# Order of the first loads, a split first weight chunk and six matmuls ahead of the first unit in a two-layer float32 kernel

## The chip, the cores and the metric

The kernel runs on one core of one Trainium2 chip. The metric is the device time of one execution in microseconds. Lower is better. All operands in memory are float32.

## The reference, cut to what matters

Two transformer layers over 256 tokens of width 1024 run one after the other. The change touches only the first microseconds of the first layer, whose mixer begins so:

```python
def hybrid_mixer(x, w_in, ml_conv_w, ml_conv_b, ml_i_bias, ml_f_bias, ...):
    proj = x @ w_in                                  # 256 x 1024 by 1024 x 2824
    ml_qk, ml_v, ml_o, ml_i, ml_f, sw_q, sw_k, sw_v = jnp.split(proj, IN_SPLITS, axis=-1)
    ml_qk = jax.nn.silu(causal_dwconv(ml_qk, ml_conv_w, ml_conv_b))   # 4 taps over time
    ml_q, ml_k = jnp.split(ml_qk, 2, axis=-1)
    h_ml = mlstm(ml_q, ml_k, ml_v, ml_o, ml_i + ml_i_bias, ml_f + ml_f_bias, ml_norm_g)
    h_sw = sliding_window_attention(..., rel_bias)   # logits + rel_bias[bucket of the distance]
    return jnp.concatenate([h_ml, h_sw], axis=-1) @ w_out
# then: layer norm, cross attention, layer norm, convolutional FFN, layer norm;
# the second layer scales and shifts by  mod = silu(c) @ mod_w + mod_b
```

## The kernel before, in words

Every large product is made of float32 halves. A value is rounded to a high half, ScalarE (ACT) writes it with a copy (line 1067 for weights, 1072 for inputs), and VectorE (DVE) writes the low half as value minus high half (line 1564). TensorE (PE) adds three matmuls for each product (`three`, line 505): high by high, low weight by high input, high weight by low input.

The weights are cut into chunks of 128 x 1024 float32 (512 KB; four row blocks of 128 by 256 columns, or two by 512). `weight_plan` writes down their order, and the queue of SP loads them in that order into six raw buffers (`NRAW`), waiting for the buffer's former chunk to be split. The high and low halves lie in four slots (`NHL`). The plan begins: chunk 0 and 1 (first unit, `qk 0`), 2 and 3 (`qk 1`), 4 (a row of `mod_w`, which DVE alone multiplies and sums, line 1581), 5 and 6 (`qk 2`), 7 (`mod_w`), 8 and 9 (`qk 3`), 10 (`mod_w`), 11 to 14 (`v`), 15 and 16 (`mod_w`), 17 and on (`o` and others). A unit is 256 output columns: two chunks, 48 matmuls.

ACT and DVE each follow one written order. `Ahead` (from its `take`) decides where the splits stand in it: a unit's `take` of a chunk first brings in chunks until three lie ahead. So DVE's order before the change is: low halves of the input pieces and of chunks 0, 1, 2; the small `w_if` (line 1622); chunk 3, row 4, chunk 5; the taps of the convolution of `qk 0` (line 1567, six instructions); the sum for the relative bias (`BGV`, line 1630); chunk 6, row 7, chunk 8; the taps of `qk 1`; then the gates (`if`, lines 1635 to 1647), a chain that goes to ACT and back; chunk 9, row 10, chunk 11; the taps of `qk 2`; and so on. ACT has the matching order; its silu of `c` (line 1095) stands after chunk 2.

PE's order (line 611) is: unit `qk 0`; one matmul for the relative bias (line 616); `qk 1`; the gates' 48 narrow matmuls (line 623); `qk 2`; `qk 3`; `v`; then the mLSTM with projections between its steps. PE has three banks for units in turn, so a unit waits for the bank's former user to be copied out: `qk 2` for the taps of `qk 0`, and the second half of `v` for the taps of `qk 2`.

Three queues issue loads. ACT's loads the input `X` in three pieces (256, 256, 512 KB). SP's loads chunks 0, 1, 2, then `vec`, `con` and `cb` (the row `c` repeated over 128 partitions), then chunk 3 and on. POOL's loads two small tables at once (`BOH`, `BNEG`, lines 2408 and 2409), and after `BGV` stores the bias table and reads it back skewed (line 2415) into `BI`, for which DVE first waits at line 1690, behind the copy at line 1679.

Of the kernel before, what the change touches and what calls it, by code (L numbers as in the profile page):

```python
# [321 lines left out]
def build(nc, A, out):  # L322
    with ExitStack() as ctx:
# [33 lines left out]
        w_hi = Signal(sem("weight_high_half"))  # L357
        w_lo = Signal(sem("weight_low_half"))
        raw_in = [dma_in(f"raw{i}_loaded") for i in range(NRAW)]
        x_in = [dma_in(f"x{i}_loaded") for i in range(3)]  # L360
        vec_in, con_in, c_in = dma_in("vectors_loaded"), dma_in("constants_loaded"), dma_in("c_loaded")
        buckets_in, masked_in = dma_in("buckets_loaded"), dma_in("masks_loaded")
        table_out, bias_in = dma_in("bias_table_stored"), dma_in("bias_rows_loaded")
# [120 lines left out]
        def slot_read(i):  # L484

            return (mm, 0) if before_in_slot[i] is None else mm.at(last_matmul(before_in_slot[i]))

        bank = {}

        def copied(name):  # L490
# [6 lines left out]
        def tensor(e):  # L497
# [4 lines left out]
            def mul(o, l, r, start=True, stop=True):  # L502
                return e.matmul(o, l, r, start=start, stop=stop, skip_group_check=True)  # L503

            def three(o, lh, ll, rh, rl, first, last, low=None):
                mul(o, lh, rh, start=first, stop=False)
                mul(o, ll, rh, start=False, stop=False)
                if low:
                    w.wait_ge(*low)
                return mul(o, lh, rl, start=False, stop=last)  # L510

            def columns(p):
# [9 lines left out]
            def units_g(keys, kt, x, outs=columns):  # L522
                bs = [lin.get(("unit", key), bank) for key in keys]
                oo = [outs(b) for b, _ in bs]
                for _, before in bs:
                    w.wait_ge(copied(before))
                for k0 in range(0, kt, HALF):
                    n = min(HALF, kt - k0)
                    for k in range(n):
                        kk = k0 + k  # L530
                        for key, parts in zip(keys, oo):
                            i = chunk[key, k0]
                            hi, lo = weight(i)
                            hx, lx = halves(x, kk)
                            w.wait_ge(w_hi.at(i), w_lo.at(i), hx)
                            if parts[0][1] is not None:
                                w.wait_ge(lx)
                            for j, (o, m, cs) in enumerate(parts):
                                first, last = kk == 0 and j == 0, kk == kt - 1
                                if m is None:  # L540
                                    t = three(o, hi[:, k, cs], lo[:, k, cs], x.hi[:, kk, :], x.lo[:, kk, :], first, last, [lx])
                                else:
                                    tk = slice(m * 128, m * 128 + 128)
                                    t = three(o, x.hi[:, kk, tk], x.lo[:, kk, tk], hi[:, k, cs], lo[:, k, cs], first, last)
                            if kk == kt - 1:
                                t.then_inc(*mm.up(("unit", key)))
                            elif k == n - 1:
                                t.then_inc(*mm.up(("read", i)))
                    if k0 + HALF < kt:
                        yield  # L550
# [57 lines left out]
            def column(o, v, m, ones, first=False, last=False):  # L608
                return mul(o, v[:, m * 128:(m + 1) * 128], ones, start=first, stop=last)

            for c in range(4):
                unit(("qk", c), 8, xin)
                if c == 0:
                    b, before = att.get("bias", bank)
                    w.wait_ge(buckets_in.at(0), vec_in.at(0), copied(before))
                    mul(b[:, 0:384], V("rel", n=128, p=32), BOH[0:32, :]).then_inc(*mm.up("bias"))
                if c == 1:
                    g, before = lin.get("if", bank)
                    wh, wl = w8("w_if")
                    w.wait_ge(copied(before), act.at("w_if hi"), dve.at("w_if lo"))  # L620
                    for n in range(2):
                        for k in range(8):
                            t = three(g[0:4, n * T:(n + 1) * T], wh[:, k, 4 * n:4 * n + 4], wl[:, k, 4 * n:4 * n + 4],
                                      xin.hi[:, k, :], xin.lo[:, k, :], k == 0, k == 7)
                    t.then_inc(*mm.up("if"))
# [425 lines left out]
        def scalar(e):  # L1051
# [3 lines left out]
            def split(i):  # L1055
                key, _, n, kind = plan[i]
                if kind is None:
                    return
                src, hi = weight_raw(i)[:, 0:n, :], weight(i)[0]
                w.wait_ge(raw_in[i % NRAW].at(i), slot_read(i) if kind else (mm, 0))  # L1060
                if kind == "pairs":
                    for j in range(2):
                        sv = src.rearrange("p k (g j d) -> p k g j d", g=2, j=2)[:, :, :, j, :]
                        hv = hi[:, :, 128 * j:128 * j + 128].rearrange("p k (g d) -> p k g d", g=2)
                        e.activation(hv, sv, ACT.Copy).then_inc(*w_hi.up((i, j), i))
                else:
                    e.activation(hi, src, ACT.Copy).then_inc(*w_hi.up(i))  # L1067
# [14 lines left out]
                e.activation(SN[0:1, 11:12], con[0:1, CON["ones"]:CON["ones"] + 1], fn).then_inc(*act.up())  # L1082

            xT = A["xT"].rearrange("(k p) t -> p k t", p=128)
            for i, (k, n) in enumerate(((0, 2), (2, 2), (4, 4))):
                e.dma_start(X[:, k:k + n, :], xT[:, k:k + n, :]).then_inc(*x_in[i].up(0))
            for i, (k, n) in enumerate(((0, 2), (2, 2), (4, 4))):
                w.wait_ge(x_in[i].at(0))
                put(xin, k, n, X[:, k:k + n, :])
                if k == 0:  # L1090
                    ahead.stage()
            ahead.stage()
            ahead.stage()
# [465 lines left out]
        def vector(e):  # L1559
# [16 lines left out]
            def split(i):  # L1576
                key, _, n, kind = plan[i]
                if kind is None:
                    v = raw[:, i % NRAW * 1024:(i % NRAW + 1) * 1024]
                    w.wait_ge(raw_in[i % NRAW].at(i), act.at("silu c"))  # L1580
                    e.scalar_tensor_tensor(out=v, in0=v, scalar=1.0, in1=CB[:, :], op0=MUL, op1=MUL,  # L1581
                                           accum_out=MOD[:, key[1]:key[1] + 1]).then_inc(*dve.up(key))
                    return
                src, (hi, lo) = weight_raw(i)[:, 0:n, :], weight(i)
                w.wait_ge(raw_in[i % NRAW].at(i), slot_read(i) if kind else (mm, 0))
                if kind == "pairs":
                    for j in range(2):
                        sv = src.rearrange("p k (g j d) -> p k g j d", g=2, j=2)[:, :, :, j, :]
                        hv, lv = (v[:, :, 128 * j:128 * j + 128].rearrange("p k (g d) -> p k g d", g=2) for v in (hi, lo))
                        w.wait_ge(w_hi.at((i, j)))  # L1590
                        tt(lv, sv, hv.bitcast(F32), SUB).then_inc(*w_lo.up(*([i] if j else [])))
                else:
                    w.wait_ge(w_hi.at(i))
                    tt(lo, src, hi.bitcast(F32), SUB).then_inc(*w_lo.up(i))

# [15 lines left out]
                        stt(o[:, b, s:T], p[:, b * T:b * T + T - s], V(wname, (K - 1 - s) * nb + i + b), o[:, b, s:T], MUL, ADD).then_inc(  # L1611
                            *dve.up((key, "tap", b, s), *([(key, b)] if last else []), *(keys if last and b else [])))

            for i, (k, n) in enumerate(((0, 2), (2, 2), (4, 4))):
                w.wait_ge(x_in[i].at(0))
                put(xin, k, n, X[:, k:k + n, :])
                if k == 0:
                    ahead.stage()
            ahead.stage()
            ahead.stage()  # L1620
# [3 lines left out]
            for c in range(4):  # L1624
                ahead.unit(("qk", c), 8)
                w.wait_ge(vec_in.at(0))
                conv(QK[:, 2 * c:2 * c + 2, :], bank["unit", ("qk", c)], 4, "ml_conv_w", 8, 2 * c, ("qk", c), ("out", ("unit", ("qk", c))))
                if c == 0:
                    w.wait_ge(mm.at("bias"), masked_in.at(0))
                    tt(BGV, bank["bias"][:, 0:384], BNEG, ADD).then_inc(*dve.up(("out", "bias")))  # L1630
                if c == 1:
# [144 lines left out]

            def resid(name, key, c):
                xc = X[:, 2 * c:2 * c + 2, :]
                w.wait_ge(mm.at(("unit", (key, c))), x_in[2].at(0))
                stt(xc, xc, ALPHA, wide2(bank["unit", (key, c)]), MUL, ADD).then_inc(*dve.up((name, "x", c), ("out", ("unit", (key, c)))))  # L1780

            def squares(name, c, sq):
# [596 lines left out]
        def sync(e):  # L2379

            w = Engine(e)
            for i, (key, src, n, kind) in enumerate(plan):
                if i == 3:
                    e.dma_start(vec[:, :], A["vecs"]).then_inc(*vec_in.up(0))
                    e.dma_start(con[:, :], A["consts"]).then_inc(*con_in.up(0))
                    e.dma_start(CB[:, :], bass.AP(tensor=A["c"].tensor, offset=0, ap=[[0, 128], [1, 1024]])).then_inc(*c_in.up(0))
                if i >= NRAW:
                    before = plan[i - NRAW]
                    if before[3] is None:
# [15 lines left out]
        def gpsimd(e):  # L2405

            w = Engine(e)
            e.dma_start(BOH[0:32, :], A["buckets"][0:32, :]).then_inc(*buckets_in.up(0))
            e.dma_start(BNEG, bass.AP(tensor=A["buckets"].tensor, offset=32 * 384, ap=[[0, 128], [1, 384]])).then_inc(*masked_in.up(0))
            w.wait_ge(dve.at(("out", "bias")))  # L2410
# [112 lines left out]
```

## Time and profile before

| | us |
|---|---|
| median of 3 runs | 917.21 |
| lowest and highest | 912.45, 917.46 |
| the profiled execution: time | 918.02 |
| the profiled execution: span | 916.2 |

The rows below come from that one profiled execution. Times in it count from the span's start. A timeline row gives start, duration, engine, line, operation, output and inputs, how many instructions it joins and, in brackets, the engine's idle time just before it and what ended that. Units and chunks can be told apart by their order.

### The profile page before, as it was taken

The page shows a single profiled execution, that of the slowest core. Times are in us where ns is not written, and L with a number is a line of the kernel's source. Part 1 is how long each engine was busy: PE and PEld are TensorE (multiplying, and loading weights), DVE is VectorE, ACT ScalarE, POOL GpSimd, SP SyncE. Part 2 cuts the span into 40 slices and gives each one's busy share as a digit, 9 for nine tenths or more (in the row PEclk, how much of TensorE's full clock was granted, in tenths as well). Part 3 has the DMA queues.
Part 4 walks back from the last instruction along what each step waited for, and adds up shares of the span by engine and source line. Part 5 has one row for each costly group of instructions (what it writes and reads, how often), then busy time and mean ns, then how long its engine had stood idle before and what let it go on. Part 6 is the DMA issues. An engine that isn't in the chain of part 4 may idle for free.

```text
span 916.2 us, 16469 instructions
## 1 busy us (share of the span) xinstructions
PE 862.0 (94%) x6648; PEld 827.1 (90%) x6648; DVE 652.5 (71%) x1009; ACT 504.3 (55%) x722; POOL 6.2 (1%) x15
## 2 busy tenths in 40 slices
PE   5999997999899999999997899999999999999995
PEld 5889996889799999999996899898998899999995
DVE  4775777678667888887857896787797866655443
ACT  5644447445447666655546746777657644444450
POOL 0200000000000000000000000000000000000000
PEclk9999999979998999999997999999998899999997
DMA  9774556856162766667852386475565387775531
GB/s 331 223 234 125 178 181 192 211 172 221 34 183 71 227 188 185 186 195 243 266 169 69 116 256 193 127 227 169 168 214 166 100 259 236 228 213 171 177 113 47
DMA packets 145580, 166.42 MB, mean 182 GB/s; under 512 B 5488, under 2 KB 135536, under 8 KB 145504
## 3 DMA queue, kind: packets, MB, share of 16 engines
q1 hardware_dynamic: 143888, 162.82, 57.0%
q0 software_dynamic: 544, 1.49, 0.8%
q8 instruction: 53, 0.87, 0.4%
q10 hardware_dynamic: 1072, 1.05, 0.3%
q14 instruction: 23, 0.19, 0.1%
HBM read 164.10 MB, written 1.25 MB: 180 GB/s over the span
## 4 chain that ended last, share of the span: by engine, by line
PE 36%; DVE 10%; ACT 6%; issue 2%; DVEq 0%; ACTq 0%
PE ps L503 36%; DVE lor L1564 4%; DVE FA L1564 3%; ACT hir L1067 2%; DVE FA L1567 1%; ACT L1405 1%; ACT X L1337 0%; DVE X L1564 0%; ACT HIH L1343 0%; DVE raw L1581 0%; ACT FA L1405 0%; ACT FA L1447 0%; DVE INL L1564 0%; DVE FA L1570 0%; ACT FA L1347 0%
## 5 line engine op out<-in xcount | busy, mean ns | idle before, releaser
L1564 DVE TENSOR_TENSOR lor<-raw,hir 128x1024 fp32r<-128x1024 f32 (+1 forms) x268 | 310.0, 1174 | 116.7 <-ACT hir L1067 109.0
L1067 ACT ACTIVATE hir<-raw 128x1024 fp32r<-128x1024 f32 (+1 forms) x260 | 261.8, 1025 | 125.2 <-PE ps L503 113.9
L503 PE MATMUL ps<-INH,hir 128*128 128x256 f32 (+1 forms) x1064 | 308.4, 290 | 15.8 <-DVE lor L1564 12.0
L503 PE MATMUL ps<-INL,hir 128*128 128x256 f32 (+1 forms) x1064 | 304.6, 286 | 1.1 <-DVE INL L1564 0.9
L503 PE MATMUL ps<-INH,lor 128*128 128x256 f32 (+1 forms) x1064 | 303.4, 285 | 0.0
L503 PE MATMUL ps<-HIH,hir 128*128 128x256 f32 x864 | 249.6, 289 | 6.5 <-DVE lor L1564 4.3
L503 PE MATMUL ps<-HIH,lor 128*128 128x256 f32 x864 | 245.9, 285 | 0.0
L503 PE MATMUL ps<-HIL,hir 128*128 128x256 f32 x864 | 245.7, 284 | 0.0
L503 PEld LDWEIGHTS ps<-INH,hir 128*128 128x128 f32 x1064 | 206.4, 194 | 19.6 <-issue 16.0
L503 PEld LDWEIGHTS ps<-INL,hir 128*128 128x128 f32 x1064 | 205.6, 193 | 2.0 <-DVE INL L1564 2.0
L503 PEld LDWEIGHTS ps<-INH,lor 128*128 128x128 f32 x1064 | 206.2, 194 | 1.0 <-issue 1.0
L503 PEld LDWEIGHTS ps<-HIH,hir 128*128 128x128 f32 x864 | 166.9, 193 | 11.7 <-issue 7.6
L503 PEld LDWEIGHTS ps<-HIH,lor 128*128 128x128 f32 x864 | 166.9, 193 | 0.6 <-issue 0.5
L503 PEld LDWEIGHTS ps<-HIL,hir 128*128 128x128 f32 x864 | 167.1, 193 | 0.0
L1567 DVE SCALAR_TENSOR_TENSOR FA<-ps,vec,FA 128x254 f32<-128x254 f32 (+2 forms) x130 | 53.2, 472 | 17.2 <-ACT FA L1077 17.2
L1581 DVE SCALAR_TENSOR_TENSOR raw<-raw,cb 128x1024 f32<-128x1024 f32 x48 | 58.2, 1218 | 0.0
L1077 ACT ACTIVATE FA<-ps,vec 128x256 f32<-128x256 f32 x58 | 29.4, 559 | 36.6 <-PE ps L503 36.6
L503 PE MATMUL ps<-FA 128*128 128x256 f32 (+6 forms) x212 | 39.2, 365 | 3.5 <-DVE FA L1564 3.0
L1564 DVE TENSOR_TENSOR HIL<-FA,HIH 128x512 fp32r<-128x512 f32 (+2 forms) x34 | 23.4, 689 | 23.8 <-ACT HIH L1072 23.2
L503 PEld LDWEIGHTS ps<-FA 128*128 128x128 f32 (+2 forms) x212 | 28.5, 174 | 10.4 <-DVE FA L1564 3.4
L1072 ACT ACTIVATE HIH<-FA 128x512 fp32r<-128x512 f32 (+2 forms) x30 | 18.8, 628 | 33.3 <-DVE FA L1567 11.7
L1564 DVE TENSOR_TENSOR FA<-FA 128x512 f32<-128x512 f32 (+2 forms) x42 | 28.1, 676 | 9.1 <-ACT FA L1447 7.1
(260 smaller groups left out, 714.7 us busy)
## 6 DMA issues: line engine op xcount, KB each, us to landing
raw<-in_w_in SPq DMA_DIRECT2D x64, 512.0 KB, 4.6
raw<-in_mod_wT SPq DMA_DIRECT2D x48, 512.0 KB, 4.5
raw<-in_ffn_w_up SPq DMA_DIRECT2D x44, 512.0 KB, 4.4
raw<-in_w_ffn_in SPq DMA_DIRECT2D x44, 512.0 KB, 4.8
raw<-in_ffn_w_down SPq DMA_DIRECT2D x20, 512.0 KB, 4.8
raw<-in_w_ffn_out SPq DMA_DIRECT2D x20, 512.0 KB, 3.4
raw<-in_xa_wkv SPq DMA_DIRECT2D x16, 512.0 KB, 4.1
raw<-in_xa_wq SPq DMA_DIRECT2D x8, 512.0 KB, 6.3
```

The costliest lines, as they stand in the source:

```text
L503: return e.matmul(o, l, r, start=start, stop=stop, skip_group_check=True)
L1067: e.activation(hi, src, ACT.Copy).then_inc(*w_hi.up(i))
L1072: e.activation(x.hi[:, k:k + n, :], src, ACT.Copy).then_inc(*act.up(*x.his(k, n)))
L1077: e.activation(o[:, b, :], p[:, b * T:(b + 1) * T], ACT.Identity, scale=V(wname, (K - 1) * nb + i + b), bias=V(bname, i + b)).then_inc(*ac ...
L1405: e.activation(dst, wide2(bank["unit", ("gl", c)]), ACT.Sigmoid).then_inc(*act.up(("out", ("unit", ("gl", c)))))
L1564: return e.tensor_tensor(o, a, b, op)
L1567: return e.scalar_tensor_tensor(out=o, in0=a, scalar=s, in1=b, op0=op0, op1=op1)
L1581: e.scalar_tensor_tensor(out=v, in0=v, scalar=1.0, in1=CB[:, :], op0=MUL, op1=MUL, accum_out=MOD[:, key[1]:key[1] + 1]).then_inc(*dve.up(key))
```

## The change

X arrives in four pieces of 256 KB. SP's order becomes chunk 0, chunk 1, `vec`, chunk 2, chunk 3, `cb`, `con`, row 4, chunk 5 and on. POOL's two tables wait until chunk 1 has landed. Chunk 0 is split by halves on ACT and DVE, and PE waits for the low weight half only ahead of the matmul that reads it. ACT and DVE bring in four chunks rather than three at the beginning, the second between input pieces 3 and 4. The bias matmul and `BGV` move behind `qk 1`. DVE fills a tile with ones, and PE multiplies it six times into a bank that nobody reads, ahead of the first unit.

```diff
-            def three(o, lh, ll, rh, rl, first, last, low=None):
+            def three(o, lh, ll, rh, rl, first, last, low=(), weight_low=()):
                 mul(o, lh, rh, start=first, stop=False)
+                w.wait_ge(*weight_low)
                 mul(o, ll, rh, start=False, stop=False)
-                if low:
-                    w.wait_ge(*low)
+                w.wait_ge(*low)
                 return mul(o, lh, rl, start=False, stop=last)
...
-                            w.wait_ge(w_hi.at(i), w_lo.at(i), hx)
+                            w.wait_ge(w_hi.at(part(i, k)), hx)
...
+            w.wait_ge(dve.at("warm"))
+            for _ in range(6):
+                t = mul(ps[7][:, 0:256], st[:, 0, 0:128], st[:, 0, :])
+            t.then_inc(*mm.up("warm"))
             for c in range(4):
                 unit(("qk", c), 8, xin)
-                if c == 0:
+                if c == 1:
                     b, before = att.get("bias", bank)
                     w.wait_ge(buckets_in.at(0), vec_in.at(0), copied(before))
...
+                if i == 0:
+                    for j in range(2):
+                        e.activation(hi[:, 2 * j:2 * j + 2, :], src[:, 2 * j:2 * j + 2, :], ACT.Copy).then_inc(*w_hi.up((0, j), 0))
+                    return
...
-            for i, (k, n) in enumerate(((0, 2), (2, 2), (4, 4))):
-                e.dma_start(X[:, k:k + n, :], xT[:, k:k + n, :]).then_inc(*x_in[i].up(0))
-            for i, (k, n) in enumerate(((0, 2), (2, 2), (4, 4))):
+            for i in range(4):
+                e.dma_start(X[:, 2 * i:2 * i + 2, :], xT[:, 2 * i:2 * i + 2, :]).then_inc(*x_in[i].up(0))
+            for i in range(4):
                 w.wait_ge(x_in[i].at(0))
-                put(xin, k, n, X[:, k:k + n, :])
-                if k == 0:
+                put(xin, 2 * i, 2, X[:, 2 * i:2 * i + 2, :])
+                if i in (0, 2):
                     ahead.stage()
             ahead.stage()
             ahead.stage()
...
+            e.memset(st[:, 0, :], 1.0).then_inc(*dve.up("warm"))
...
-                if c == 0:
+                if c == 1:
                     w.wait_ge(mm.at("bias"), masked_in.at(0))
                     tt(BGV, bank["bias"][:, 0:384], BNEG, ADD).then_inc(*dve.up(("out", "bias")))
...
             for i, (key, src, n, kind) in enumerate(plan):
-                if i == 3:
+                if i == 2:
                     e.dma_start(vec[:, :], A["vecs"]).then_inc(*vec_in.up(0))
+                if i == 4:
+                    e.dma_start(CB[:, :], bass.AP(tensor=A["c"].tensor, offset=0, ap=[[0, 128], [1, 1024]])).then_inc(*c_in.up(0))
                     e.dma_start(con[:, :], A["consts"]).then_inc(*con_in.up(0))
-                    e.dma_start(CB[:, :], bass.AP(tensor=A["c"].tensor, offset=0, ap=[[0, 128], [1, 1024]])).then_inc(*c_in.up(0))
...
             w = Engine(e)
+            w.wait_ge(raw_in[1].at(1))
             e.dma_start(BOH[0:32, :], A["buckets"][0:32, :]).then_inc(*buckets_in.up(0))
```

DVE's split of chunk 0 and its input pieces are cut in the same way as ACT's.

## Rows read from the trace of the kernel before

**Rows 1.** Page, part 1: busy time of each engine.
```profile
PE 862.0 (94%) x6648; PEld 827.1 (90%) x6648; DVE 652.5 (71%) x1009; ACT 504.3 (55%) x722; POOL 6.2 (1%) x15
```

**Rows 2.** Timeline of the first unit, all engines.
```profile
4.92 0.63 ACT L1072 ACTIVATE INH<-X 128x512 fp32r<-128x512 f32 x1 [1.27 <-DMA X<-in_xT]
5.46 1.04 ACT L1067 ACTIVATE hir<-raw 128x1024 fp32r<-128x1024 f32 x1
...
7.93 0.55 PE L503 MATMUL ps<-INH,hir 128*128 128x256 f32 x1 [7.93 <-DVE lor L1564]
...
11.81 1.06 ACT L1072 ACTIVATE INH<-X 128x1024 fp32r<-128x1024 f32 x1 [2.83 <-DMA X<-in_xT]
...
15.44 0.36 PE L503 MATMUL ps<-INH,hir 128*128 128x256 f32 x1 [2.42 <-DVE lor L1564]
...
19.95 0.91 PE L503 MATMUL ps<-FA,vec 32*128 32x384 f32 x2
...
20.79 0.39 PE L503 MATMUL ps<-INH,hir 128*128 128x256 f32 x1
```

**Rows 3.** Timeline of DVE from chunk 5 to the taps of `qk 2`.
```profile
20.62 1.22 DVE L1564 TENSOR_TENSOR lor<-raw,hir 128x1024 fp32r<-128x1024 f32 x1
21.75 2.42 DVE L1567 SCALAR_TENSOR_TENSOR FA<-ps,vec,FA 128x255 f32<-128x255 f32 x6
24.09 0.55 DVE L1564 TENSOR_TENSOR FA<-ps,FA 128x384 f32<-128x384 f32 x1
...
27.97 2.42 DVE L1567 SCALAR_TENSOR_TENSOR FA<-ps,vec,FA 128x255 f32<-128x255 f32 x6
32.33 0.86 DVE L1570 TENSOR_SCALAR SQ<-ps,vec 4x256 f32<-4x256 f32 x2 [1.93 <-PE ps L503]
...
40.07 1.21 DVE L1564 TENSOR_TENSOR lor<-raw,hir 128x1024 fp32r<-128x1024 f32 x1
...
43.49 2.41 DVE L1567 SCALAR_TENSOR_TENSOR FA<-ps,vec,FA 128x255 f32<-128x255 f32 x6
```

**Rows 4.** Timeline of ACT: the high half of chunk 5.
```profile
19.21 1.06 ACT L1067 ACTIVATE hir<-raw 128x1024 fp32r<-128x1024 f32 x1 [0.98 <-DMA raw<-in_w_in]
```

**Rows 5.** Timeline of PE: chunk 9's first matmul, second half of `v`.
```profile
41.42 0.36 PE L503 MATMUL ps<-INH,hir 128*128 128x256 f32 x1 [0.64 <-DVE lor L1564]
...
45.95 0.50 PE L503 MATMUL ps<-hir,INH 128*128 128x512 f32 x1 [0.76 <-DVE FA L1567]
```

**Rows 6.** DMA issues at 1.3 us: size, us to landing (chunk 1; table `BOH`).
```profile
raw<-in_w_in SPq DMA_DIRECT2D x1, 512.0 KB, 8.3
...
FA<-in_buckets POOLq DMA_DIRECT2D x1, 48.0 KB, 5.0
```

**Rows 7.** Windows of PE: stretch, busy, granted clock, DMA share, GB/s.
```profile
6.40:9.20 2.80, 1.27 (x6) 1.00 0.97 239
9.20:19.20 10.00, 7.58 (x39) 0.83 1.06 400
16.00:18.00 2.00, 2.00 (x12) 0.50 1.04 394
...
143.20:146.00 2.80, 2.80 (x12) 1.00 0.63 170
...
152.30:155.00 2.70, 2.70 (x13) 0.52 0.86 319
```

**Rows 8.** Timeline of PE: the matmuls that end the idle times before the last two of Rows 7.
```profile
143.16 0.47 PE L503 MATMUL ps<-hir,HIH 128*128 128x512 f32 x1 [2.60 <-DVE lor L1564]
...
152.27 2.76 PE L732 MATMUL ps<-con,FA 128*128 128x128 f32 x12 [2.64 <-DVE FA L1570]
```

**Rows 9.** Timeline of POOL (store of the bias table, reads back), and of DVE's line 1679.
```profile
24.94 0.55 POOL L2411 DMA_DIRECT2D toeplitz<-FA  x1 [22.44 <-DVE FA L1564]
28.44 4.24 POOL L2415 DMA_DIRECT2D FA<-toeplitz  x8 [2.95 <-DMA toeplitz<-FA]
...
60.29 0.16 DVE L1679 COPY small<-ps 128x8 f32<-128x8 f32 x1
```

More of the change, by code:

```diff
@@ L359, in build @@
         raw_in = [dma_in(f"raw{i}_loaded") for i in range(NRAW)]
-        x_in = [dma_in(f"x{i}_loaded") for i in range(3)]
+        x_in = [dma_in(f"x{i}_loaded") for i in range(4)]
         vec_in, con_in, c_in = dma_in("vectors_loaded"), dma_in("constants_loaded"), dma_in("c_loaded")
@@ L486, in slot_read, with part @@
             return (mm, 0) if before_in_slot[i] is None else mm.at(last_matmul(before_in_slot[i]))
+        def part(i, k):
+            return i if i else (0, k // 2)
         bank = {}
@@ L534, in units_g @@
                             hx, lx = halves(x, kk)
-                            w.wait_ge(w_hi.at(i), w_lo.at(i), hx)
+                            w.wait_ge(w_hi.at(part(i, k)), hx)
                             if parts[0][1] is not None:
-                                w.wait_ge(lx)
+                                w.wait_ge(w_lo.at(i), lx)
                             for j, (o, m, cs) in enumerate(parts):
@@ L540, in units_g @@
                                 if m is None:
-                                    t = three(o, hi[:, k, cs], lo[:, k, cs], x.hi[:, kk, :], x.lo[:, kk, :], first, last, [lx])
+                                    t = three(o, hi[:, k, cs], lo[:, k, cs], x.hi[:, kk, :], x.lo[:, kk, :], first, last, [lx],
+                                              [w_lo.at(part(i, k))])
                                 else:
@@ L1592, in split @@
                 else:
+                    for j in range(0 if i else 2):
+                        w.wait_ge(w_hi.at((0, j)))
+                        k = slice(2 * j, 2 * j + 2)
+                        tt(lo[:, k, :], src[:, k, :], hi[:, k, :].bitcast(F32), SUB).then_inc(*w_lo.up((0, j), 0))
+                    if i == 0:
+                        return
                     w.wait_ge(w_hi.at(i))
@@ L1612, in conv @@
                             *dve.up((key, "tap", b, s), *([(key, b)] if last else []), *(keys if last and b else [])))
-            for i, (k, n) in enumerate(((0, 2), (2, 2), (4, 4))):
+            e.memset(st[:, 0, :], 1.0).then_inc(*dve.up("warm"))
+            for i in range(4):
                 w.wait_ge(x_in[i].at(0))
-                put(xin, k, n, X[:, k:k + n, :])
-                if k == 0:
+                put(xin, 2 * i, 2, X[:, 2 * i:2 * i + 2, :])
+                if i in (0, 2):
                     ahead.stage()
@@ L1778, in resid @@
                 xc = X[:, 2 * c:2 * c + 2, :]
-                w.wait_ge(mm.at(("unit", (key, c))), x_in[2].at(0))
+                w.wait_ge(mm.at(("unit", (key, c))), x_in[3].at(0))
                 stt(xc, xc, ALPHA, wide2(bank["unit", (key, c)]), MUL, ADD).then_inc(*dve.up((name, "x", c), ("out", ("unit", (key, c)))))
```

## The prediction

> **What bounds the kernel now.** I read the page first: PE is busy 94% of the span [rows 1], so a microsecond won at the start is worth one at the end only if PE then finds its next operands ready. The page can't tell that, and its mean hides the start. The chain that ended last is no help here either, since it doesn't reach back to the first microseconds. So I went through the timeline of the first 60 us engine by engine, asking of each idle time what ended it.
>
> PE has two weak stretches. Its first matmul starts at 7.93, after the low half of chunk 0; its second half-unit starts at 15.44, after 2.42 idle; the first unit gives way to the bias matmul at 19.95 [rows 2]. From 20.79 it runs without a gap until chunk 9's low half holds it for 0.64 (41.42) and the taps of `qk 2` for 0.76 (45.95) [rows 5]. DVE is the engine to watch in between: from chunk 5's low half at 20.62 one instruction follows another to the end of the taps of `qk 1` at 30.39; then it waits 1.93 for PE's gate matmuls, until 32.33 [rows 3]. That is the last place where PE is late for DVE. Behind it stands a serial chain between DVE and ACT, and behind that, in DVE's written order, chunk 9 at 40.07 [rows 3]. And chunk 5 itself is not held by PE: ACT waits 0.98 for its load, to 19.21 [rows 4].
>
> So the start has two clocks: PE's, which the change moves, and that of chunk 5's arrival with DVE's queue behind it.
>
> **The loads.** All queues share the DMA engines, which are full: 400 GB/s from 9.2 to 19.2, and 239 at a share of 0.97 from 6.4 to 9.2 [rows 7]. Ahead of chunk 5 stand the same bytes before and after (all of X, six chunks counting row 4, `vec`, `con`, `cb`, the tables); only their order differs. So chunk 5 lands at 19.2 again. The slow stretch costs 2.8 x (400 - 239)/400 = 1.1 us. I lay it to POOL's larger table, which no single row shows; moved behind chunk 1, it should come a few microseconds later, still ahead of chunk 5. Bounds: 18.1 if the loss vanishes, 20.3 if it is paid twice; I take 19.2, since the same transfers run.
>
> **The first unit.** ACT's copies of the first pieces step by 0.54 (4.92 to 5.46) [rows 2]: X's first piece and both halves of chunk 0 are copied by 6.6, the first low half follows by 7.0. Chunk 1 landed at about 1.3 + 8.3 = 9.6 [rows 6]. With POOL silent and only X beside it, it lands earlier, 7.4 to 9.6; behind X's third piece ACT copies it by about 10.1, DVE's low half is there at 11.4, and X's fourth piece, now copied ahead of chunk 2 and no longer at 11.81 [rows 2], is split by 12. Then 24 matmuls remain. PE took 40.78 - 20.79 = 20.0 us for 168 of them (`qk 1`, gates, `qk 2`, half of `qk 3`) [rows 2, 5], 0.119 each, so 24 take 2.9: the unit ends at 14.2, against 19.95.
>
> The six added matmuls are of full float32. The bias matmul, the nearest row, takes 20.79 - 19.95 = 0.84 for 384 columns [rows 2], so 256 columns take 0.56 and six 3.4, or 6.7 at half clock. From about 1 us (an estimate: the fill of ones is one short instruction) they end between 4.4 and 7.7, when the first pair of halves is ready at 7.0: at most 0.7 lost. The additional instructions of ACT and DVE (one piece of X and one half chunk each) and the finer waits fall into time in which both wait for loads; without that cover each costs its fixed part of 0.05 to 0.1 (two steps of 0.54 for 1.06).
>
> **What PE's gain runs into.** PE now does `qk 1`, the bias matmul (0.84) and the gates. From 20.79 to 32.33 was 11.5, so the gates end at 14.2 + 11.5 + 0.8 = 26.5. DVE isn't there yet. Its work from chunk 5 to the taps of `qk 1` is the same, with `BGV` at another place in it. It starts 0.35 earlier: ACT's copy ends at 19.21 + 1.06 = 20.27 [rows 4], where before DVE was held until 20.62 by row 4 (its silu of `c` came late). `cb` lands some 3.6 us ahead of chunk 5 (1.45 MB at 400), about 15.6, so silu and row 4 are done in time, by 19.5. Then the gate chain on DVE starts at 32.33 - 1.93 - 0.35 = 30.05. Gain there: 2.28. The other 3.5 us of PE's gain become a new wait. It follows that the first unit may end as late as 17.7 at no cost; the number 14.2 need not be good.
>
> **The new wait.** PE reaches chunk 9 at 14.2 + 0.8 + 20.0 = 35.0, but its low half is 2.28 earlier only, so PE resumes at 41.42 - 2.28 = 39.14: a stall of 4.1 in place of 0.64. Stalls of 2.42 and 2.64 were followed by granted clocks of 0.50 and 0.52, the 1.2 GHz level; one of 2.60 was followed by 1.00, 2.4 GHz [rows 2, 7, 8]. So the 24 matmuls of chunk 9 cost 2.9 at best and 5.7 wholly at the lower level. I take 4.5, what 24 took from 15.44 to 19.95 behind the nearest such stall [rows 2]. Three more of `v`, about 0.8 (41.42 + 2.9 to 45.95 - 0.76), bring PE to 39.14 + 4.5 + 0.8 = 44.4, where the taps of `qk 2`, done at 45.90 - 2.28 = 43.6 [rows 3], no longer hold it. Before, that point was 45.95. Gain 1.5; 2.3 with the clock kept, 0.3 with all 24 slow.
>
> The Trainium skill (TensorE: Matmul & The Clock Gate, "What's actually happening") says that the reduced clock is the default and that activity lifts it. By that rule the restart at 39.14 is slow and the gain 0.3 to 1.5; by the row that kept 1.00 it would be 2.3. Two rows of three side with the rule.
>
> Behind 45.95 PE is in use nearly throughout and every chain starts from points that are 1.5 to 2.3 earlier, so I carry 1.5 to the end. `BGV` now ends near 30.0 instead of 24.64. Store and reads ended their issue at 32.7 before [rows 9], so at 38 now; with some 6 to land, `BI` is there by 44, when DVE asks for it behind 60.29 [rows 9]. Free; without that cover it would cost 5.4.
>
> **Sum.** Chunk 5's start -0.35, the wait for the gates -1.93, slow chunk 9 +0.8: -1.5. The profiled execution goes from 918.02 to 916.5 (its span of 916.2 to 914.7). It lies 0.8 above the median of 917.21, so the median becomes 915.7.
>
> **The rivals.** (a) PE's gain arrives whole: 19.95 - 14.2 = 5.8, 911.4. For it: after 20.79 PE waits for others 1.4 us in 25. Against it: DVE would have to be at the gates by 26.5, so chunk 5 would have to land 3.5 us earlier, and the bytes allow 1.1. Chance 0.12.
>
> (b) Nothing is left: chunk 5 lands a microsecond later because the tables disturb loads that now matter, or the clock stays low through chunk 9: 916.5 to 918. Chance 0.2.
>
> (c) Slower: POOL's first table comes late. It is issued behind chunk 1, at 7.4 to 9.6 rather than 1.3, and landed 5.0 after issue [rows 6], so 12.4 to 14.6. PE's bias matmul waits for it at 14.2 + 5.7 = 19.9, with the gates queued behind it, and so DVE and chunk 9. The 3.5 us in hand cover it until 23.4; at 25.7 the gates end at 32.3, as before, and each later microsecond is lost: a landing at 28 gives 919.5. What could cause it: POOL now makes descriptors while DVE works, which it didn't at 1.3. Against it: at 24.94 POOL issued the table's store in 0.55 while DVE's next low half, behind `BGV` of 24.09, was under way [rows 3], and its reads, begun during the taps of 27.97, took 0.53 each (4.24 for 8) [rows 9]. Chance 0.06.
>
> The Trainium skill (GPSIMD Engine Reference, "Key points") states that GpSimd shares its SBUF interfaces with VectorE and contends with instructions that have two SBUF inputs, as the low halves have. By that rule (c) could come about; the issue of 0.55 beside such an instruction disagrees.
>
> (d) X and chunk 1 don't land earlier: the first unit then ends near 17, within the 17.7, and the time is 915.7 all the same.
>
> **How the numbers follow.** The forecast (with (d)) has 0.62: gains of 0.3 to 2.3, with chunk 5's bounds 3.4, so 913.8 to 916.9. The three runs differ by 5.0 us with nothing changed, more than any term here, and a median may fall on either side. From (a) and a low median (912.45 - 1.5 = 910.9) I set 910.5; from (b) and the edge of (c) 918.3. About 1% (9 us) is what a measurement here can tell. No case reaches it; for what I can't see: faster 0.03, same 0.95, slower 0.02.
>
> **What would show it.** Right: the first unit ends near 14; ACT's copy of chunk 5 still starts near 19.2; no wait before DVE's gate instructions, which start near 30; PE stalls some 4 us ahead of chunk 9, followed by a granted clock near 0.5. Wrong: chunk 5 before 18 or after 20.5, a PE wait ahead of the bias matmul, or PE's start of `v`'s second half outside 43.5 to 45.7.

## The result, and the profile after

The changed kernel took 910.54 us (median of 9 runs, 909.33 to 914.14), the kernel before 916.2 beside it (9 runs, 912.45 to 919.4). The ratio is 0.9949 with a 95% interval of 0.9932 to 0.9966: 3.1 to 6.2 us faster. The forecast of 915.7 had the sign right and the size "within 1%". Its range began at 910.5, so it held the time by 0.04 us, and that is luck: the edge came from rival (a) and a low median, and the forecast's own bounds were 913.8 to 916.9. The gain is two to four times the 1.5 us of the sum, and that is what has to be explained.

The profiled execution has a span of 910.9, 5.3 less than before. Busy times, from part 1 of its page:

```profile
PE 864.8 (95%) x6660; PEld 828.2 (91%) x6660; DVE 652.5 (72%) x1012; ACT 504.6 (55%) x724; POOL 6.2 (1%) x15
```

Nothing became cheaper here: PE has 2.8 us more than in [rows 1], where the ones matmuls alone add 4.4. The gain is idle time of PE that went, and some time at the lower clock. The timeline of PE at the start (start, duration, engine, line, operation; in brackets the idle time before it and what ended it):

```profile
1.19 4.37 PE L507 MATMUL ps<-st 128*128 128x256 f32 x12 [1.19 <-DVE st L1633]
6.29 0.39 PE L507 MATMUL ps<-INH,hir 128*128 128x256 f32 x1 [0.74 <-ACT hir L1072]
...
10.65 0.39 PE L507 MATMUL ps<-INH,hir 128*128 128x256 f32 x1 [0.50 <-ACT hir L1080]
11.98 0.39 PE L507 MATMUL ps<-INH,lor 128*128 128x256 f32 x1 [0.94 <-DVE lor L1577]
...
20.57 0.91 PE L507 MATMUL ps<-FA,vec 32*128 32x384 f32 x2
...
38.60 0.58 PE L507 MATMUL ps<-INH,lor 128*128 128x256 f32 x1 [2.84 <-DVE lor L1577]
...
43.56 0.40 PE L507 MATMUL ps<-hir,INH 128*128 128x512 f32 x1
```

Beside [rows 2]: the second half-unit starts at 10.65 in place of 15.44, the first unit ends at 14.8 in place of 19.95. But chunk 9 holds PE for 2.84 now, not for 0.64 [rows 5], and `v`'s second half starts 2.39 earlier (45.95 to 43.56), without a wait. Where the other 2.8 us in between went is seen on DVE (its timeline over the same stretch as in [rows 3]) and on ACT (chunk 5's high half, [rows 4]):

```profile
19.90 1.22 DVE L1577 TENSOR_TENSOR lor<-raw,hir 128x1024 fp32r<-128x1024 f32 x1 [1.31 <-ACT hir L1080]
...
29.14 0.55 DVE L1577 TENSOR_TENSOR FA<-ps,FA 128x384 f32<-128x384 f32 x1
29.60 0.85 DVE L1583 TENSOR_SCALAR SQ<-ps,vec 4x256 f32<-4x256 f32 x2
34.40 0.41 DVE L1580 SCALAR_TENSOR_TENSOR st<-SQ 4x256 f32<-4x256 f32 x1 [3.94 <-ACT SQ L1129]
37.34 1.21 DVE L1577 TENSOR_TENSOR lor<-raw,hir 128x1024 fp32r<-128x1024 f32 x1
40.75 2.41 DVE L1580 SCALAR_TENSOR_TENSOR FA<-ps,vec,FA 128x255 f32<-128x255 f32 x6
```

```profile
18.71 1.06 ACT L1080 ACTIVATE hir<-raw 128x1024 fp32r<-128x1024 f32 x1 [2.44 <-DMA raw<-in_w_in]
```

DVE no longer waits for the gates (29.60 carries no bracket), and they start 2.73 earlier than at 32.33. Chunk 5 came 0.50 earlier. The windows of PE show the loads (stretch, PE's busy time and matmuls, granted clock, DMA share, GB/s) and the clock behind the stall:

```profile
6.40:9.20 2.80, 2.30 (x18) 1.00 1.08 391
9.20:12.00 2.80, 1.36 (x11) 1.00 1.10 397
12.00:15.00 3.00, 3.00 (x25) 1.00 0.97 336
...
38.60:39.50 0.90, 0.90 (x4) 0.50 1.01 137
39.50:42.00 2.50, 2.50 (x14) 0.54 0.98 144
42.00:44.00 2.00, 2.00 (x14) 1.00 1.01 403
```

The stretch at 239 GB/s [rows 7] is gone from its place; one at 336 stands at 12 to 15, behind POOL's issues at 7.90 and 8.53. It costs 3.0 x (400 - 336)/400 = 0.5 in place of 1.1. The difference is about the 0.5 by which chunk 5 came earlier; that it is the cause isn't shown, since chunk 5 itself scatters: ACT copies it at 18.62 to 19.39 in the six traces with this order of loads, at 19.21 to 19.73 in the four with the old one.

Landmarks of PE in both traces (starts of matmuls that end an idle time, or its like in the other trace; at 463.43 the finer wait puts it one matmul further on) show where the 5.3 us come together:

| place on PE | before | after | gain so far |
|---|---|---|---|
| `v`, second half | 45.95 | 43.56 | 2.4 |
| matmul at 143.16 of before | 143.16 | 140.23 | 2.9 |
| its like at 195.88 | 195.88 | 191.31 | 4.6 |
| 276.91 | 276.91 | 272.76 | 4.2 |
| 463.43 | 463.43 | 458.71 | 4.7 |
| 712.28 | 712.28 | 707.03 | 5.3 |
| span | 916.2 | 910.9 | 5.3 |

So half of it comes up behind `v`. The experiments take these pieces apart.

### The profile page after: what moved, and what is told of

The parts are those of the page before. It is cut to its first block, busy times and chain, and to the rows that moved or that the text cites. A ratio compares the mean times of both kernels' runs of the same rounds, so it can differ in the third digit from the quotient of the medians.

```text
span 910.9 us, 16356 instructions
## 1 busy us (share of the span) xinstructions
PE 864.8 (95%) x6660; PEld 828.2 (91%) x6660; DVE 652.5 (72%) x1012; ACT 504.6 (55%) x724; POOL 6.2 (1%) x15
## 4 chain that ended last, share of the span: by engine, by line
PE 34%; DVE 12%; ACT 7%; issue 2%; DVEq 0%; ACTq 0%
PE ps L507 34%; DVE lor L1577 5%; DVE FA L1577 3%; ACT hir L1080 2%; DVE FA L1580 1%; ACT L1418 1%; ACT X L1350 0%; DVE raw L1594 0%; DVE X L1577 0%; ACT HIH L1356 0%; ACT FA L1418 0%; ACT FA L1460 0%; DVE INL L1577 0%; DVE FA L1583 0%; ACT FA L1360 0%
```

## The experiments

**The finer wait apart from the start.** `three` serves every unit of the kernel, and so does its new wait. One kernel keeps the new start but waits for both halves of all chunks but chunk 0, as before; the other has only the finer wait, with the old start.

```
-                            w.wait_ge(w_hi.at(part(i, k)), hx)
+                            w.wait_ge(w_hi.at(part(i, k)), hx, *([w_lo.at(i)] if i else []))
```

> The changed kernel, but PE waits for both halves of a weight chunk ahead of its first matmul, as before the change, for every chunk but the first. Theory A: the waits on the high half alone, in all units, account for what the gain grows by behind 276 us (4.15 us there, 5.25 at 712 in the two traces): the span is longer by 0.7 to 1.2 us, in steps of 0.1 to 0.2 wherever PE waits for a low half, and PE's wait ahead of chunk 9 is 0.1 longer. Theory B: the growth comes from where the granted clock falls, and the finer wait adds nothing: same as the changed kernel within 0.3 us, and the idle times behind 276 us are as in it.

Measured: 912.37 us (12 runs), ratio to before 0.9955 (0.9935 to 0.9975). Its span is 910.7 against 910.9 of the changed kernel, its median 1.8 higher, which doesn't decide between the two theories.

```
-                            w.wait_ge(w_hi.at(i), w_lo.at(i), hx)
+                            w.wait_ge(w_hi.at(i), hx)
...
                 mul(o, lh, rh, start=first, stop=False)
+                w.wait_ge(*weight_low)
                 mul(o, ll, rh, start=False, stop=False)
```

> The kernel before with only this part of the change: PE waits for the low half of a weight chunk ahead of the second matmul, not of the first. Theory A: 0.7 to 1.2 us faster than before, all of it behind 276 us and the first 200 us alike. Theory B: within 0.3 us of before. Neither expects the 4.7 us of the whole change.

Measured: 912.96 us (12 runs), ratio 0.9968 (0.9947 to 0.9988), 2.9 us, which neither of the two expectations had. Each part gains by itself; by these ratios the two gains can't be told from each other. What the finer wait does is plain at one place in mid-kernel; the timelines of PE around 410 us of the kernel before and of the changed one (the one with the coarse wait again waits 0.97 for the high half):

```profile
414.54 0.36 PE L503 MATMUL ps<-HIH,hir 128*128 128x256 f32 x1 [0.93 <-ACT hir L1067]
```

```profile
410.00 0.39 PE L507 MATMUL ps<-HIH,lor 128*128 128x256 f32 x1 [0.78 <-DVE lor L1577]
```

With it one matmul, on the high half, is done ahead of the wait. The price of it is read where no other edit interferes, from the idle time near 276.91 to that at 463.43: the four traces with the coarse wait take 186.5 to 187.5 (mean 187.0), the nine with the finer one 185.9 to 186.9 (mean 186.4). The clock does interfere, with 4.6 to 6.6 us at the lower level in every one of these traces. With half of PE's busy time in them taken off, and up to the same matmul, the means are 184.3 and 183.7. Both ways that is about 0.6 us over this stretch. The rest of the 2.9 us of the second kernel is something else: in its trace the start is no earlier (`v`'s second half at 47.25), but it has fewer stretches at the lower clock, as the last of these experiments shows.

The timed runs say the same. Each has its mean granted clock on record, and time and clock go together: straight lines of one slope, fitted to the 89 runs of the kernel before, the changed one and these two that have it, fall by 0.70 us for each 0.001 of clock. At like clock (an estimate from these lines, with 95% intervals) the changed kernel is 3.8 us faster than the one before (3.0 to 4.6), the new start with the coarse wait 3.3 (2.6 to 4.0), and the finer wait alone 0.5 (-0.2 to 1.3). What the finer wait was timed at beyond that goes with the clock, which has a mean of 0.9687 in its 12 runs and of 0.9663 in the 29 of the kernel before beside them. The lines count every fall of the clock as the clock's, also one that an edit brings about.

**Is PE's gain at the start used at all?** Rival (a) said yes, and its 911.4 lies close to the time. Fourteen more matmuls of ones push PE's first unit back; a second kernel drops the ones altogether.

```
-            for _ in range(6):
+            for _ in range(20):
```

> The changed kernel with twenty matmuls of ones instead of six: 14 more of 0.36 us each at the higher clock (4.37 us for six in the trace includes the lower one), so the first unit starts near 10.5 to 11.5 and ends 1 to 3 us later. Theory of the stated prediction (DVE's queue behind chunk 5 sets the pace; PE has 2.84 us in hand ahead of chunk 9): no loss up to 2.8, so within 0.5 us of the changed kernel, and PE's wait ahead of chunk 9 shrinks by what the first unit is later. Rival (PE's gain at the start is what counts): the whole delay is lost, 1 to 3 us.

Measured: 910.23 us (10 runs), ratio 0.9946 (0.9923 to 0.997). The timeline of its PE, and the window at chunk 9:

```profile
1.19 10.49 PE L507 MATMUL ps<-st 128*128 128x256 f32 x40 [1.19 <-DVE st L1633]
11.33 0.47 PE L507 MATMUL ps<-INH,hir 128*128 128x256 f32 x1
...
38.58 0.39 PE L507 MATMUL ps<-INH,lor 128*128 128x256 f32 x1 [0.43 <-DVE lor L1577]
...
43.21 0.50 PE L507 MATMUL ps<-hir,INH 128*128 128x512 f32 x1 [0.94 <-DVE FA L1580]
```

```profile
38.00:40.00 2.00, 1.57 (x14) 1.00 1.07 137
```

PE starts its first unit 5.04 us later than in the changed kernel, has its bias matmul 2.4 later (22.96), and reaches chunk 9 at the same 38.6. The wait there is 0.43 instead of 2.84, the clock stays at 1.00, and `v`'s second half comes 0.35 earlier. So rival (a) is out: 2.4 us of PE's time at the start cost nothing. The time of this kernel isn't told from that of the changed one. (The added matmuls took 0.44 each, (10.49 - 4.37)/14, and not the 0.36 expected.)

```
-            w.wait_ge(dve.at("warm"))
-            for _ in range(6):
-                t = mul(ps[7][:, 0:256], st[:, 0, 0:128], st[:, 0, :])
-            t.then_inc(*mm.up("warm"))
```

> The changed kernel without the six matmuls of ones and without the fill. The first 24 matmuls then run at the lower clock as before the change (0.21 us apart, not 0.12): the first unit ends 0 to 2 us later. Theory of the stated prediction: nothing lost, since PE waits 2.84 us ahead of chunk 9 anyway; that wait shrinks. Rival: 1 to 2 us lost.

Measured: 909.9 us (4 runs), ratio 0.9922 (0.9891 to 0.9953). Without the ones the first steps between matmuls are 0.21 and the bias matmul comes 0.4 later (20.97). PE's wait ahead of chunk 9 was to shrink and is 2.84 again: chunk 5 and DVE's gates come 0.68 later in this trace, for a reason that isn't shown. The window behind the wait is slow for longer:

```profile
42.00:44.00 2.00, 2.00 (x11) 0.50 0.94 305
```

It loses 1.8 against the changed kernel by the place of 143.16, and is timed no slower. The six matmuls bring nothing that can be measured.

**Does the time hang on chunk 5?** The load of `con` goes from ahead of chunk 5 to two chunks later.

```
                 if i == 4:
                     e.dma_start(CB[:, :], ...)
+                if i == 6:
                     e.dma_start(con[:, :], A["consts"]).then_inc(*con_in.up(0))
```

> The changed kernel with one load moved: the constants (448 KB) go out behind chunk 5 and no longer ahead of it. Theory of the stated prediction (chunk 5's landing starts DVE's queue, which sets when PE may go on): at 400 GB/s chunk 5 lands 1.1 us earlier, ACT copies it from 17.6 and not 18.71, DVE's gate instructions start near 28.5 and not 29.60, PE resumes chunk 9 near 37.5 and the second half of the unit v near 42.5, and 1.1 us is gained at 140 us. Rival (PE's own gain at the start counts): nothing moves.

Measured: 908.5 us (9 runs), ratio 0.9926 (0.9905 to 0.9946), 2 us under the changed kernel's median. ACT's chunk 5, DVE's gates and PE's two waits all come earlier:

```profile
17.26 1.06 ACT L1080 ACTIVATE hir<-raw 128x1024 fp32r<-128x1024 f32 x1 [0.88 <-DMA raw<-in_w_in]
...
28.80 0.86 DVE L1583 TENSOR_SCALAR SQ<-ps,vec 4x256 f32<-4x256 f32 x2
...
37.80 0.39 PE L507 MATMUL ps<-INH,lor 128*128 128x256 f32 x1 [0.43 <-DVE lor L1577]
...
42.42 0.51 PE L507 MATMUL ps<-hir,INH 128*128 128x512 f32 x1 [0.94 <-DVE FA L1580]
```

Chunk 5 comes 1.45 earlier, the gates 0.80, `v`'s second half 1.14. The second clock of the start is indeed chunk 5 with DVE's queue behind it; a part of chunk 5's advance is lost to DVE's own work ahead of it.

**Does chunk 9 have to stand behind the gate chain?** In the changed kernel DVE waits 3.94 for ACT's gate chain (34.40 above) with chunk 9 queued behind. Here ACT and DVE stage two chunks ahead of that wait.

```
                 if c == 1:
+                    ahead.stage()
+                    ahead.stage()
                     ig, fg, ab, ex = (v[0:4, :] for v in ROWS[0:4])
                     w.wait_ge(dve.at("fg"))
...
+                    ahead.stage()
+                    ahead.stage()
                     w.wait_ge(act.at("softplus"))
```

> The changed kernel with ACT's and DVE's order altered at one place: chunk 9 (and row 10 on DVE) is split ahead of the gate chain's wait for ACT, in which DVE sits idle for 3.94 us, and no longer behind the chain. Theory: PE no longer waits 2.84 us at chunk 9, the granted clock stays at 1.00 behind it, and DVE is done with the taps of qk 2 about 2.3 us earlier (2 x 1.14 of work moved into idle time), so the second half of v starts near 41.0 and not 43.56: 2.3 to 2.6 us gained at 140 us. Rival (PE isn't held by DVE's order): nothing gained.

Measured: 907.89 us (8 runs), ratio 0.9906 (0.9877 to 0.9935). DVE's wait is 1.67, and PE has none at chunk 9:

```profile
34.51 0.41 DVE L1582 SCALAR_TENSOR_TENSOR st<-SQ 4x256 f32<-4x256 f32 x1 [1.67 <-ACT SQ L1131]
...
41.05 0.50 PE L507 MATMUL ps<-hir,INH 128*128 128x512 f32 x1 [1.36 <-DVE FA L1582]
```

`v`'s second half is 2.5 earlier than in the changed kernel, but the idle of 1.36 is followed by a granted clock of 0.57 from 41 to 45, and at the place of 143.16 only 0.8 is left. A stall taken away gave way to a shorter one, and that one too was followed by the lower clock.

With both edits:

> The changed kernel with both edits: constants behind chunk 5, and chunk 9 and row 10 split ahead of the gate chain's wait. If both act on the same chain one after the other they add up: chunk 5 1.4 us earlier and the taps of qk 2 2.5 us earlier again, so the second half of v starts near 39.6 (43.56 - 1.4 - 2.6), or near 39.3 if PE's own readiness there (35.4 + 2.9 + 0.7 = 39.0) were the bound; 3.5 to 4 us less than the changed kernel at 140 us and at the end, about 906.5 to 907.5. If they overlap, no more than the better of the two: near 41.0, 907.9.

Measured: 908.9 us (6 runs), ratio 0.991 (0.9888 to 0.9933), not the 906.5 to 907.5 expected if they add up. In the trace they nearly do, with `v`'s second half 3.2 earlier than in the changed kernel (1.1 and 2.5 for each alone):

```profile
40.32 0.50 PE L507 MATMUL ps<-hir,INH 128*128 128x512 f32 x1 [0.81 <-DVE FA L1582]
```

The clock stays at 1.00 behind this idle, and at the place of 143.16 the kernel is 3.1 ahead of the changed one. The timed medians of the three (908.5, 907.9, 908.9) can't be told apart. All three are some 8 us below the kernel before, and below the changed kernel's, but their intervals overlap with its.

The same order of chunk 9 in the kernel before:

> The kernel before with only chunk 9 and row 10 split ahead of the gate chain's wait. Two bounds, theory: DVE's taps of qk 2 come 2.3 us earlier, but PE, which the start still holds, reaches v only at about 45.0 (first trace of before) or 46.2 (second), so the second half of v starts 0.8 to 0.9 us earlier (45.1 or 46.3), a third of the 2.6 us that the same edit gave in the changed kernel. Rival (DVE's order alone is the bound): 2.3 us earlier here too.

Measured, one run: 909.14 us, span 907.3. `v`'s second half starts at 43.17 without a wait. The expectation missed, for a reason that matters for the whole account: PE's clock happened to stay at 1.00 through the second half of the first unit in this trace (window 14 to 20, the same instructions as in the kernel before):

```profile
14.00:20.00 6.00, 4.07 (x27) 1.00 1.07 396
```

The bias matmul comes at 18.96 instead of 19.95, and the wait ahead of the gates is 0.44 instead of 1.93. One trace can't tell more.

**POOL's table at once, as before.** The wait for chunk 1 on POOL is taken out of the changed kernel.

```
             w = Engine(e)
-            w.wait_ge(raw_in[1].at(1))
```

> The changed kernel, but POOL loads its two tables at once, as before the change. Theory of the stated prediction: the slow stretch of the loads comes back near 6.4 to 9.2, X's later pieces land about 1 us later and the first unit ends about 1 us later, while chunk 5 (the same bytes ahead of it) lands within 0.5 us of 18.7 and the second half of v starts within 0.5 us of 43.6. Rival (the tables' place is what made the loads faster): chunk 5 and the second half of v are 1 us later too.

Measured, one run: 914.4 us, span 912.6. The window of PE and ACT's chunk 5:

```profile
6.40:9.20 2.80, 2.07 (x13) 1.00 0.98 285
```

```profile
19.09 1.06 ACT L1080 ACTIVATE hir<-raw 128x1024 fp32r<-128x1024 f32 x1 [1.39 <-DMA raw<-in_w_in]
```

The slow stretch is back at 6.4 to 9.2, and the one at 12 to 15 is gone (410 GB/s): the transfers that POOL starts are its cause, as the prediction supposed. X's last piece is copied 1.9 later (12.44 instead of 10.50) and PE's second half-unit starts 1.9 later, but chunk 5 only 0.38, within its scatter, and `v`'s second half not at all (43.60). That is rival (d), made to happen: up to `v`, a late first unit alone costs nothing. The span is 1.7 above the changed kernel's all the same; 2.1 come up between the places of 143.16 and 195.88, a stretch that the next experiment shows to differ with no edit.

**The same two kernels once more.** A second trace of each.

> The kernel before once more, for a second trace of the same instructions. Theory (what grows between 143 and 200 us and between 463 and 497 is where the granted clock falls, which differs from run to run): the stretches at 0.50 lie elsewhere than in the first trace (15-20, 152-156, 196-207, 271-283, 469-474, 480-484, 493-501, 643-648, 705-719), the stretch from the idle time at 143 to the one at 196 takes 51.1 or 52.7 us, and that from 463 to 497 takes 30.9 or 34.0, with the clock deciding. Rival (the kernel's instructions decide): the same stretches as in the first trace within 0.3 us.

> The changed kernel once more, for a second trace of the same instructions. Theory (the clock differs from run to run): the first 37 us repeat within 0.7 us, PE waits 2 to 3.5 us ahead of chunk 9, and the stretches at 0.50 behind 60 us lie elsewhere than in the first trace (140-145, 192-203, 267-278, 465-469, 475-479, 488-496, 639-643, 700-715); the time differs by what their sum differs, at 0.25 to 0.5 us for each. Rival: the same stretches.

Measured: 916.81 us (span 915.0) and 914.73 us (span 912.9). The stretch from the place of 143.16 to that of 195.88, where the largest step of the table above is (1.6), is 52.7 and 51.1 in the first pair of traces; in the second pair it is 51.0 before and 52.7 after. The step has changed sides. The windows of PE over it say why, first trace and second trace of the kernel before, then of the changed kernel:

```profile
145.00:150.00 5.00, 4.10 (x17) 1.00 0.61 171
150.00:155.00 5.00, 2.73 (x13) 0.74 0.91 327
```

```profile
145.00:150.00 5.00, 5.00 (x18) 0.73 0.52 153
150.00:155.00 5.00, 3.19 (x21) 1.00 0.97 315
```

```profile
140.00:145.00 5.00, 4.77 (x14) 0.66 0.39 111
...
150.00:155.00 5.00, 5.00 (x33) 1.00 0.75 237
```

```profile
140.00:145.00 5.00, 4.00 (x17) 1.00 0.36 107
...
150.00:155.00 5.00, 5.00 (x23) 0.71 0.74 224
```

Of two neighbouring places one gets the lower clock, and which one it is differs between two executions of the same kernel. All 13 traces bear this out: seven with the earlier place slow take 51.0 to 51.1, five with the later one 52.6 to 53.1, and the finer wait alone, with both, 52.7. So 1.6 of the 5.3 us is not the change's.

The second trace of the changed kernel missed its expectation at the start. The clock fell in the first unit, which ended 1.7 later, and PE waited 1.57 ahead of chunk 9 where 2 to 3.5 were expected; `v`'s second half came at 43.63 all the same.

```profile
12.00:15.00 3.00, 2.86 (x16) 0.65 1.02 325
```

A larger piece of this kind showed between the experiments. From the place of 463.43 to 497.37 six traces (both of before, both of after, the one with the tables at once and the one with both edits) take 33.8 to 34.0, and seven (all other experiments) 30.8 to 30.9, with the same instructions. The window of the changed kernel and that of the one with twenty matmuls:

```profile
460.00:470.00 10.00, 10.00 (x75) 0.83 0.85 275
```

```profile
460.00:470.00 10.00, 10.00 (x87) 1.00 0.80 265
```

3.0 us hang on that. It explains 3.0 of the 4.7 by which the span of the kernel with twenty matmuls (906.2) is below the changed one's, and 3.0 of the 4.2 by which that of the finer wait alone (912.0) is below the first of the kernel before (the place lies behind the stretch that priced it at 0.6). Why the clock falls there in some traces and not in others is open.

## Why the prediction was right, and where it was mis-sized

The signs that the prediction named for being right are there, with a stall of 2.84 in place of some 4 and `v`'s second half (43.56) at the edge of its 43.5 to 45.7. The sum of 1.5 was too small: by `v` the gain was 2.4, and two gains behind it weren't in the sum.

**The loads.** "The same transfers run", so chunk 5 again at 19.2: it came at 18.71. The cause of the slow stretch was named rightly and its move foreseen; what failed is that it costs as much in its new place. By the rates it costs 0.5 instead of 1.1, which nothing here ties to chunk 5 beyond doubt. The bound of 18.1 held.

**The first unit.** It ended at 14.8 (14.2 forecast), and that this number need not be good was borne out twice: with the unit 2.4 later (twenty matmuls) and with its second half 1.9 later (tables at once), nothing behind was late.

**What PE's gain runs into.** The gates start at 29.60, not 30.05: the 0.35 for DVE's start was 0.72 with the earlier chunk 5, the rest as forecast, with the wait of 1.93 gone and a new wait further on. `BI`, `BGV` and POOL's later reads were free as costed: the reads are issued at 32.84, and PE and DVE show no wait for them.

**The new wait.** 2.84 in place of 4.1: PE got there 0.8 later than forecast (35.8), and the low half was ready 0.5 sooner. The clock fell to 0.50, as two rows of three would have it. The rule of the Trainium skill (TensorE: Matmul & The Clock Gate, "What's actually happening"), by which the reduced clock is the default, agrees with that. The 24 matmuls took 4.3 (4.5 forecast). The gain at `v`'s second half was 2.4 where the sum said 1.5: 0.5 from the earlier low half, 0.2 from those matmuls, 0.1 from the three of `v`.

**The term left out.** "The finer waits fall into time in which both wait for loads" was said of the start and is true there. The rest of the kernel was forgotten, where the same function runs: some 0.6 us by the traces, costed at nothing.

**The carry.** "I carry 1.5 to the end": the gains of the start do reach the end, by the traces (2.4 at 43.56, 2.9 at 140.23, none of it given back by the end). They even grow, at one place:

```profile
140.23 0.47 PE L507 MATMUL ps<-hir,HIH 128*128 128x512 f32 x1 [2.23 <-DVE lor L1577]
```

PE waits 2.23 to 2.25 here in all nine traces with the new start, and 2.60, as in [rows 8], in all four with the old one: 0.4 that the sum hasn't. What the new start does there isn't shown.

And the base that 1.5 was subtracted from was one execution. In the kernel before, the start itself hangs on the clock: in three traces with the same instructions up to there DVE's gates start at 31.34, 32.33 and 33.51 (the first is the one with chunk 9 staged early, the last the second trace of the kernel before):

```profile
31.34 0.86 DVE L1572 TENSOR_SCALAR SQ<-ps,vec 4x256 f32<-4x256 f32 x2 [0.44 <-PE ps L503]
```

```profile
33.51 0.87 DVE L1570 TENSOR_SCALAR SQ<-ps,vec 4x256 f32<-4x256 f32 x2 [2.07 <-PE ps L503]
```

The latter trace had the clock at 0.54 in the second half of the first unit,

```profile
14.00:20.00 6.00, 4.42 (x21) 0.54 1.06 394
```

and `v`'s second half at 47.1. In the changed kernel PE has time in hand there, and its two traces have the gates at 29.60 and 30.01 and `v` at 43.56 and 43.63. So the change takes a chance out of the start. It puts another one in, the clock behind the stall at chunk 9: with the coarse wait and without ones it is still 0.50 from 42 to 44, where the changed kernel has 1.00, and `v` came at 44.92 and 45.31. The gain at `v` is 2.4 by the first pair of traces, 3.5 by the second, and about 1.4 against the start with the gates at 31.34 (an estimate: they are 0.99 earlier than at 32.33). With 0.4 for the wait at 143.16 and 0.6 for the finer wait that makes 2.4 to 4.5 us. It overlaps the measured 3.1 to 6.2, and the 3.8 at like clock lies in it. The 5.3 of the two spans is 2.4, 0.4, 0.6 and 1.6 of the clock; 0.3 in small steps is left.

**The rivals.** (a) gave the best number for the wrong reason, and with it the edge that held the range: PE's lead is not used. (b) didn't happen, since chunk 5 came earlier; its other form, a clock that stays low through chunk 9, took part of the gain in two of the experiments' traces (44.92 and 45.31). (c) didn't: POOL issued the first table in 0.63 while DVE ran a low half (7.90 to 8.59), and the second in 0.59 with DVE idle, against 0.63 and 0.59 at 1.28 and 1.91 before. The contention that the Trainium skill (GPSIMD Engine Reference, "Key points") states for instructions with two SBUF inputs left no trace in the first of these issues.

```profile
7.90 0.63 POOL L2430 DMA_DIRECT2D FA<-in_buckets  x1 [7.46 <-DMA raw<-in_w_in]
8.53 0.59 POOL L2431 DMA_DIRECT2D FA<-in_buckets  x1
```

**Open.** What decides, in like instructions, whether the clock falls near 465 to 484 us. And whether the higher mean clock of the finer wait alone (0.9687 against 0.9663) is its doing: an edit that shifts PE by tenths may change how often the clock falls, but nothing here shows how.

## What to carry to other kernels

An engine's gain at the start of a kernel goes only as far as the next thing that runs on another clock: here a load's arrival and the queue of another engine behind it. By the traces it paid to move that (1.1 us at `v` for the load, 2.5 for the staging ahead of a long wait) and not to speed up PE further. A wait that is loosened in a shared helper has to be costed at all its callers. And before a few us between two traces are laid to an edit, a second trace of each kernel shows what moves without one.

## What the runs showed of the hardware

The clock that a window prints counts only from the trace's first clock record on. That record stands at 12.44 in the kernel before and at 10.78 in the one without ones, just where the steps between 256-column matmuls go from 0.21 to 0.12. Ahead of it there is no record, and the windows print 1.00 (6.40 to 9.20 in [rows 7]) while the matmuls follow each other by 0.21, as they do at 0.50 further on. The steps are the safer reading. The timeline of PE of the kernel without ones, where the step changes:

```profile
10.44 0.41 PE L507 MATMUL ps<-INL,hir 128*128 128x256 f32 x1
10.65 0.35 PE L507 MATMUL ps<-INH,hir 128*128 128x256 f32 x1
10.84 0.28 PE L507 MATMUL ps<-INH,lor 128*128 128x256 f32 x1
```

With the six ones ahead the step is 0.12 from the third matmul of the first unit on (7.40).

Idle times of like length are not followed by like clocks: 2.84 ahead of chunk 9 by 0.50, 1.36 by 0.57, 0.94, 0.81 and 0.43 by 1.00, but 2.60 in [rows 7, 8] by 1.00 too; and near 465 us the clock fell in six traces of thirteen. Within their spans the 13 traces have from 52 to 68 us at the lower level on record, and PE loses at most half of that: 26 to 34 us of some 910.

Small tables that POOL loads, one row of them repeated to 128 partitions, slowed all loads together from about 400 to between 224 and 285 GB/s over 2.8 us (five traces) at a DMA share of 0.92 to 0.98 when they were issued with the first loads, and to between 325 and 364 over 3.0 us (eight traces) when they were issued behind chunk 1.
